# A fourth buffer for the experts' split weights, the inputs' low term a tile later, and tokens chosen by halves

## The edit

It does three things. (1) The split weights get a fourth buffer, and the terms of a tile are made four tiles ahead of their use, instead of three. (2) The low term of the next expert's inputs, which VectorE made right after their high term, is made after the low term of one more weight tile. (3) The affinities lie as 32 rows of 512: row s * 16 + e holds half s of the tokens for expert e. The 128 best of each half are found in the same 16 rounds. The lists of both halves, each also reversed, are turned into columns; position i of the first half's list is compared with position 127 - i of the second half's, and the larger of the two is taken, with its token. That gives the 128 best of both halves, in another order.

```diff
+CUT_W = (24576, 28672, 32768, 44032)
 STAGED = [8192 + 2048 * i for i in range(8)]
-GF_ROW, XS, XST, HID, CUT_W, HIDT, YE, XSF = 48128, 0, 2048, 6144, 24576, 36864, 40960, 43008
+GF_ROW, XS, XST, HID, HIDT, YE, XSF = 48128, 0, 2048, 6144, 36864, 40960, 43008
...
         self.work = self.view(47104, T)[0:NE, :]
+        self.halves_of = self.view(47104, T // 2)[0:2 * NE, :]
         self.aff = self.view(TOPK + 416, TT * NE).rearrange("p (t e) -> p t e", t=TT)
-        self.best = self.view(TOPK, CAP)[0:NE, :]
-        self.which = self.view(TOPK + 128, CAP).bitcast(U32)[0:NE, :]
-        self.which_f = self.view(TOPK + 256, CAP)[0:NE, :]
+        self.best = self.view(TOPK, CAP)[0:2 * NE, :]
+        self.which = self.view(TOPK + 128, CAP).bitcast(U32)[0:2 * NE, :]
+        self.which_f = self.view(TOPK + 256, CAP)[0:2 * NE, :]
+        self.best_back = self.view(TOPK + 672, CAP)[0:2 * NE, :]
+        self.which_back = self.view(TOPK + 800, CAP)[0:2 * NE, :]
+        self.choice = self.view(TOPK + 928, 8 * NE)
+        self.of_first, self.token = self.view(TOPK + 1056, NE), self.view(TOPK + 1072, NE)
...
-        self.expert_w = [self.split(f"expert_w{i}", CUT_W + 4096 * i, 2048) for i in range(3)]
+        self.expert_w = [self.split(f"expert_w{i}", at, 2048) for i, at in enumerate(CUT_W)]
...
+    place = lambda t: 2 * (t % (TT // 2)) + t // (TT // 2)
+    turns(pe, m, [(m.bank(0)[:, place(t) * NE:(place(t) + 1) * NE], m.work[:, t * P:(t + 1) * P]) for t in range(TT)]
           ).then_inc(*pe.done("logits_turned"))
     pe.hold(0, 1, "logits_shifted")
     pe.wait_ge(*at("affinity"))
-    pe.claim(0, 2)
-    turns(pe, m, [(m.bank(0, T)[0:NE, t * P:(t + 1) * P], m.aff[:, t, :]) for t in range(TT)]
-          ).then_inc(*pe.done("affinity_turned"))
-    pe.hold(0, 2, "affinity_rows")
+    pe.claim(0)
+    turns(pe, m, [(m.bank(0)[0:2 * NE, t * P:(t + 1) * P], m.aff[:, 2 * t:2 * t + 2, :].rearrange("p s e -> p (s e)"))
+                  for t in range(TT // 2)]).then_inc(*pe.done("affinity_turned"))
+    pe.hold(0, 1, "affinity_rows")
     pe.claim(2)
     pe.wait_ge(*at("which_float"))
-    turns(pe, m, [(m.bank(2)[:, 0:NE], m.best), (m.bank(2)[:, NE:2 * NE], m.which_f)]
-          ).then_inc(*pe.done("choice_turned"))
+    turns(pe, m, [(m.bank(2)[:, 2 * n * NE:2 * (n + 1) * NE], choice) for n, choice in enumerate(
+        (m.best, m.best_back, m.which_f, m.which_back))]).then_inc(*pe.done("choice_turned"))
     pe.hold(2, 1, "routed")
...
-    dve.e.tensor_copy(m.work, m.bank(0, T)[0:NE, :]).then_inc(*dve.done("affinity_rows"))
+    dve.e.tensor_copy(m.halves_of, m.bank(0)[0:2 * NE, :]).then_inc(*dve.done("affinity_rows"))
     for r in range(CAP // 8):
         eight = slice(8 * r, 8 * r + 8)
         dve.wait_ge(*dve.turn)
-        dve.e.max(m.best[:, eight], m.work).then_inc(*dve.done("best", r))
-        dve.wait_ge(*dve.turn)
-        dve.e.max_index(m.which[:, eight], m.best[:, eight], m.work).then_inc(*dve.done("which", r))
-        dve.wait_ge(*dve.turn)
-        dve.e.match_replace(m.work, m.best[:, eight], m.work, NEG).then_inc(*dve.done("taken", r))
+        dve.e.max(m.best[:, eight], m.halves_of).then_inc(*dve.done("best", r))
+        dve.wait_ge(*dve.turn)
+        dve.e.max_index(m.which[:, eight], m.best[:, eight], m.halves_of).then_inc(*dve.done("which", r))
+        dve.wait_ge(*dve.turn)
+        dve.e.match_replace(m.halves_of, m.best[:, eight], m.halves_of, NEG).then_inc(*dve.done("taken", r))
     dve.wait_ge(*dve.turn)
+    dve.e.tensor_copy(m.best_back, m.best[:, ::-1]).then_inc(*dve.done("turned_back", 0))
+    dve.e.tensor_copy(m.which_back, m.which[:, ::-1]).then_inc(*dve.done("turned_back", 1))
     dve.e.tensor_copy(m.which_f, m.which).then_inc(*dve.done("which_float"))
+
+
     dve.wait_ge(*at("choice_turned"))
-    dve.e.tensor_copy(m.gate, m.bank(2)[:, 0:NE]).then_inc(*dve.done("gate_columns"))
-    dve.e.tensor_copy(m.index, m.bank(2)[:, NE:2 * NE]).then_inc(*dve.done("routed"))
+    dve.e.tensor_copy(m.choice, m.bank(2, 8 * NE)).then_inc(*dve.done("routed"))
+    first, second = m.choice[:, 0:NE], m.choice[:, 3 * NE:4 * NE]
+    first_token, second_token = m.choice[:, 4 * NE:5 * NE], m.choice[:, 7 * NE:8 * NE]
+    dve.wait_ge(*dve.turn)
+    dve.e.tensor_tensor(m.gate, first, second, ALU.max).then_inc(*dve.done("gate_columns"))
+    dve.e.tensor_tensor(m.of_first, first, second, ALU.is_ge).then_inc(*dve.done("of_first"))
+    dve.e.tensor_scalar(second_token, second_token, float(T // 2), None, ALU.add).then_inc(*dve.done("token", 0))
+    dve.wait_ge(*dve.turn)
+    dve.e.tensor_tensor(m.token, first_token, second_token, ALU.subtract).then_inc(*dve.done("token", 1))
+    dve.wait_ge(*dve.turn)
+    dve.e.tensor_tensor(m.token, m.token, m.of_first, ALU.mult).then_inc(*dve.done("token", 2))
+    dve.wait_ge(*dve.turn)
+    dve.e.tensor_tensor(m.index, m.token, second_token, ALU.add).then_inc(*dve.done("index_columns"))
     dve.end("route")
...
+CUTS = 4
...
-    if n >= 3:
-        act.wait_ge(*m.at("expert_mm", n - 3))
+    if n >= CUTS:
+        act.wait_ge(*m.at("expert_mm", n - CUTS))
     act.wait_ge(*m.at(f"expert_in_{n % 8}", n))
-    act.e.activation(m.expert_w[n % 3].high, m.staged[n % 8], ACT.Copy).then_inc(*act.done("expert_high", n))
+    act.e.activation(m.expert_w[n % CUTS].high, m.staged[n % 8], ACT.Copy).then_inc(*act.done("expert_high", n))
...
-        lane.e.tensor_tensor(m.expert_w[n % 3].low, m.staged[n % 8], m.expert_w[n % 3].high.bitcast(F32), ALU.subtract
+        lane.e.tensor_tensor(m.expert_w[n % CUTS].low, m.staged[n % 8], m.expert_w[n % CUTS].high.bitcast(F32), ALU.subtract
...
-                    part("weight", x, 4 * c + 2 * n + r + 3)
+                    part("weight", x, 4 * c + 2 * n + r + CUTS)
             part("hidden", x, c)
             if c:
                 part("turn", x, c - 1)
@@ -1532,9 +1557,11 @@
                     part("inputs", x + 1, 0)
                 if x + 2 < NE:
                     part("gather", x + 2, 0)
+            if c == 3 and x + 1 < NE:
+                part("inputs_low", x + 1, 0)
             if c == 4:
                 part("turn", x, 3)
-            part("weight", x, 16 + c + 3)
+            part("weight", x, 16 + c + CUTS)
...
-                    w = m.expert_w[t % 3].rearrange("p (k n) -> p k n", k=4)
+                    w = m.expert_w[t % CUTS].rearrange("p (k n) -> p k n", k=4)
...
+        if kind == "inputs_low":
             dve.wait_ge(*at("inputs_high", x))
-            dve.wait_ge(*dve.turn)
+            dve.wait_ge(*at("inputs_dve", x, DT - 1))
             dve.e.tensor_tensor(m.xsT[i].low, m.xsF, m.xsT[i].high.bitcast(F32), ALU.subtract
                                 ).then_inc(*dve.done("inputs_low", x))
...
     experts_gone(m, dve)
-    for n in range(3):
+    for n in range(CUTS):
         low_expert_weight(m, dve, n)
     part("inputs", 0, 0)
+    part("inputs_low", 0, 0)
     expert_order(part)
...
-            pool.wait_ge(*at("routed"))
+            pool.wait_ge(*at("index_columns"))
```

More of the change, by code:

```diff
@@ L78 @@
     "dve_steps": ("row_scale", "ones", "masks", "one_more", "lb_max", "lb_first", "lb_second", "key_raw", "state_raw",
-                  "gate_sums", "branch_sum", "logits_peak", "affinity_sum", "best", "which", "taken", "gate_columns",
+                  "gate_sums", "branch_sum", "logits_peak", "affinity_sum", "best", "which", "taken", "gate_columns", "turned_back", "of_first", "token",
                   "query_gain", "heads_gained", "by_cosine", "by_sine", "roped_queries", "roped_keys", "rate_step",
@@ L95 @@
     "act_route": ("h2_ready", "affinity_exp"),
-    "dve_route": ("logits", "logits_shifted", "affinity", "affinity_rows", "which_float", "routed"),
+    "dve_route": ("logits", "logits_shifted", "affinity", "affinity_rows", "which_float", "routed", "index_columns"),
     "dve_residual": ("mixer_gained", "residual", "x_normed"),
@@ L1387, in pe_route @@
     pe.wait_ge(*at("logits"))
-    turns(pe, m, [(m.bank(0)[:, t * NE:(t + 1) * NE], m.work[:, t * P:(t + 1) * P]) for t in range(TT)]
+    place = lambda t: 2 * (t % (TT // 2)) + t // (TT // 2)
+    turns(pe, m, [(m.bank(0)[:, place(t) * NE:(place(t) + 1) * NE], m.work[:, t * P:(t + 1) * P]) for t in range(TT)]
           ).then_inc(*pe.done("logits_turned"))
@@ L1585, in pe_experts @@
             t = EXPERT_TILES * x + 16 + c
-            w = m.expert_w[t % 3].rearrange("p (k n) -> p k n", k=2)
+            w = m.expert_w[t % CUTS].rearrange("p (k n) -> p k n", k=2)
             pe.wait_ge(*at(f"expert_low_{low_lane(t)}", t))
```

## The computation

```python
def moe_expert_choice(h, router_w, w_gate, w_up, w_down):
    B_, T, _ = h.shape
    cap = CAPACITY_FACTOR * T // N_EXPERTS
    aff = jax.nn.softmax((h @ router_w).astype(jnp.float32), axis=-1)
    gate, idx = lax.top_k(jnp.swapaxes(aff, 1, 2), cap)
    bidx = jnp.arange(B_)[:, None, None]
    xs = h[bidx, idx]
    hid = jax.nn.silu(jnp.einsum('becd,edf->becf', xs, w_gate)) * jnp.einsum('becd,edf->becf', xs, w_up)
    ye = jnp.einsum('becf,efd->becd', hid, w_down) * gate[..., None].astype(h.dtype)
    return jnp.zeros_like(h).at[bidx, idx].add(ye)
```

## The kernel as it stood

| | before |
|---|---|
| median of 3 runs | 4043.77 us (4039.49 to 4045.77) |
| the profiled execution, and its span | 4041.66 us, 4040.3 us |
| mean granted TensorE clock | 0.955 |
| PE busy | 3582.8 us, 89% |
| DVE busy | 2129.4 us, 53% |
| ACT busy | 1565.0 us, 39% |
| POOL busy | 502.5 us, 12% |
| moved by DMA | 567.46 MB, mean 140 GB/s |

### Profiler output for the unedited kernel

How to read it: one execution, slowest core, us unless ns; L and a number is a source line. 1 busy time by engine, 2 the same in 40 slices (tenths; PEclk the granted TensorE clock), 3 DMA queues, 4 the chain that set the end, 5 groups by cost and what they waited for, 6 DMA issues and landing times. The chain is left out here.

```text
span 4040.3 us, 38227 instructions
## 1 busy us (share of the span) xinstructions
PE 3582.8 (89%) x16036; PEld 2690.2 (67%) x16036; DVE 2129.4 (53%) x2204; ACT 1565.0 (39%) x1553; POOL 502.5 (12%) x278
## 2 busy tenths in 40 slices
PE   6999889999993699999999999488598999999997
PEld 2466664368841577777777777366477787787786
DVE  1055552231224788888888888455886243232332
ACT  2011102231101567767677677326675232121221
POOL 0020110000000122222222222002300010010010
PEclk8999999999997899999999999799899999999999
DMA  5100004112041699999999999300101111111111
GB/s 200 47 22 11 16 6 140 42 37 89 27 151 63 239 342 369 347 349 359 353 353 364 346 360 327 121 16 11 42 1 42 32 47 53 42 47 47 47 47 63
DMA packets 316172, 567.46 MB, mean 140 GB/s; under 512 B 14829, under 2 KB 115169, under 8 KB 316001
## 3 DMA queue, kind: packets, MB, share of 16 engines
q1 hardware_dynamic: 311392, 548.24, 38.0%
q0 software_dynamic: 4608, 16.78, 1.7%
HBM read 539.81 MB, written 25.17 MB: 140 GB/s over the span
## 5 line engine op out<-in xcount | busy, mean ns | idle before, releaser
L1515 DVE TENSOR_TENSOR expert_w_low<-arena,expert_w_high 128x2048 fp32r<-128x2048 f32 x336 | 842.6, 2527 | 198.0 <-ACT expert_w_high L1508 197.4
L1508 ACT ACTIVATE expert_w_high<-arena 128x2048 fp32r<-128x2048 f32 x384 | 734.4, 1917 | 387.3 <-PE psum L401 320.9
L401 PE MATMUL psum<-expert_w_high,xsT_high 128*128 128x512 f32 x1024 | 406.7, 397 | 45.9 <-POOL expert_w_low L1515 40.7
L401 PE MATMUL psum<-expert_w_high,xsT_low 128*128 128x512 f32 x1024 | 400.3, 391 | 0.0
L401 PE MATMUL psum<-expert_w_low,xsT_high 128*128 128x512 f32 x1024 | 400.2, 391 | 0.0
L2565 DVE TENSOR_TENSOR ffn_w_low<-arena,ffn_w_high 128x1024 fp32r<-128x1024 f32 x72 | 88.3, 1226 | 531.7 <-ACT ffn_w_high L2559 531.7
L414 PE MATMUL psum<-ident,arena 128*128 128x128 f32 (+2 forms) x1330 | 189.0, 281 | 148.0 <-DVE arena L1449 63.6
L1515 POOL TENSOR_TENSOR expert_w_low<-arena,expert_w_high 128x2048 fp32r<-128x2048 f32 x48 | 223.8, 4663 | 739.7 <-ACT expert_w_high L1508 739.7
L401 PE MATMUL psum<-h3T_high,ffn_w_high 128*128 128x512 f32 x768 | 301.1, 392 | 13.6 <-DVE arena L2664 7.3
L401 PE MATMUL psum<-h3T_high,ffn_w_low 128*128 128x512 f32 x768 | 300.7, 392 | 0.0
L401 PE MATMUL psum<-h3T_low,ffn_w_high 128*128 128x512 f32 x768 | 300.4, 391 | 0.0
(11 more groups left out here) (328 smaller groups left out, 6256.8 us busy)
## 6 DMA issues: line engine op xcount, KB each, us to landing
arena<-in_expert_w_gate SPq DMA_DIRECT2D x128, 1024.0 KB, 7.6
arena<-in_expert_w_up SPq DMA_DIRECT2D x128, 1024.0 KB, 7.9
arena<-in_expert_w_down SPq DMA_DIRECT2D x128, 1024.0 KB, 8.5
arena<-in_ada_w SPq DMA_DIRECT2D x12, 2048.0 KB, 10.4
arena<-in_w_up SPq DMA_DIRECT2D x48, 512.0 KB, 3.7
arena<-in_w_in SPq DMA_DIRECT2D x44, 512.0 KB, 3.8
arena<-in_w_down SPq DMA_DIRECT2D x24, 512.0 KB, 3.7
arena<-in_x SPq DMA_DIRECT2D x4, 1024.0 KB, 16.0
```

Source lines behind the costliest of these rows:

```text
L401: mm = pe.e.matmul(out, x, y, start=(first and n == 0 and k == 0), stop=(last and n == len(pairs) - 1 and k == 2))
L1508: act.e.activation(m.expert_w[n % 3].high, m.staged[n % 8], ACT.Copy).then_inc(*act.done("expert_high", n))
L1515: lane.e.tensor_tensor(m.expert_w[n % 3].low, m.staged[n % 8], m.expert_w[n % 3].high.bitcast(F32), ALU.subtract).then_inc(*lane.done(f"ex ...
```

## Expected

The prediction took nearly full DMA engines to bound the experts, and the choice of tokens to be on the path before them. Sum: 4043.8 - 23 (choice) - 23 (experts) = 3998 us, range 3946 to 4020.

## Timing with the edit

Run time stayed within half a per cent, down by 0.27%.

| | before | after |
|---|---|---|
| median | 4043.15 us, 10 runs (4037.81 to 4045.93) | 4032.12 us, 10 runs (4028.88 to 4033.48) |
| ratio to before, 95% interval | | 0.9973, 0.9964 to 0.9982 |
| span of the profiled execution | 4040.3 us | 4027.6 us |
| mean granted TensorE clock | 0.955 | 0.945 |

The change takes 11 us off the kernel, 0.27%.

What follows compares the result with a forecast made beforehand.

Steps and rivals of the forecast that it cites:

- The choice of tokens: VectorE's 48 token-choosing passes: 0.52 us saved each, 25 us in all, less 2.5 us for the longer tail; about -23 us.
- The waits that the fourth buffer removes: Experts: TensorE's waits for low terms, 53.9 us for GpSimd's and 19.2 us for VectorE's, should go; 73 us on offer.
- The inputs' low term a tile later: Experts: moved behind a tile, to help remove TensorE's 19.2 us of waits for VectorE; counted within the 73 us.
- The full DMA engines: Experts: DMA engines, 0.98 busy at 352 GB/s, are nearly full; about 23 us gained, TensorE then waits for weights.
- lesser case: Experts: packets go faster with more of them queued, so all 73 us come: 3948 us; three chances in ten.

## Review

### Why the prediction was right in two steps and wrong in two

**The choice of tokens: right.** The prediction took 25 us off for 48 passes over half the width, and gave 2.5 back for the merging. The passes went from about 1.21 to 0.67 us. From the copy of the logits ahead of the choice to the first gather VectorE's path became 24.8 us shorter (26.3 us at the gather, of which 1.5 us were there before the choice), and with the choice by halves alone the kernel took 4016.7 us, against 4042.0 for the kernel before beside it. That is 25 us, where 23 were forecast. The longer tail cost less than the 2.5 us put down for it: from the end of the last pass to the first gather it was 1.9 us before and 3.5 us after.

**The waits that the fourth buffer removes: right, once it stands alone.** Before, TensorE waited 53.9 us for GpSimd's low terms and 19.2 us for VectorE's, and 73 us were said to be on offer. With four buffers and the inputs' low term at its old place the kernel took 3949.8 us, 66.9 us less than with three. Not all of the waits went: 15.5 us for GpSimd's low terms stayed. So 57.5 us of listed waits were removed and 66.9 us came of it; where the other 9 came from isn't shown.

**The inputs' low term a tile later: wrong, and the main cause of the outcome.** This is the move of the low term of the next expert's inputs behind one more weight tile. The prediction counted it as part of the gain, put its cost at nothing, and didn't ask what the instruction would then stand beside, and what would stand behind it. With four buffers the move costs 82.4 us (4032.1 against 3949.8 us), more than the fourth buffer brings. It happens in three links:

- The move and the fourth buffer together put the instruction beside GpSimd's low term of the expert's tile 23, the last of its 24. Both read two operands from SBUF. VectorE's instruction, the later of the two, was held until 1.1 us after GpSimd's end: 5.58 us instead of 1.23. With that tile made by VectorE instead, the instruction took 1.22 us in the same place, and the kernel 3979.8 us, 52.3 us less. The kernel before already showed it: two weight terms of VectorE's, the first beside a tile of GpSimd's that ended at 1962.91, took 6.28 us instead of twice 2.29. The Trainium skill has this on its page "SBUF — State Buffer", section "Who interferes with whom": a VectorE instruction with two inputs in SBUF contends with a GpSimd instruction that reads SBUF; the ports that the two share are an exclusive lock, and the order of issue decides who blocks. This case's trace agrees: VectorE's started 0.35 us after GpSimd's and was the one held. It also agrees on the other half, that one SBUF input doesn't contend: the hidden low term reads PSUM and SBUF, and took 0.69 us beside a running tile of GpSimd's, from 1945.37 us in the kernel with the low term put back.

```profile
1944.93 4.93 POOL L1540 TENSOR_TENSOR expert_w_low<-arena,expert_w_high 128x2048 fp32r<-128x2048 f32 x1 [17.95 <-ACT expert_w_high L1533]
```

```profile
1945.37 0.69 DVE L1683 TENSOR_TENSOR hidT_low<-psum,hidT_high 128x512 fp32r<-128x512 f32 x1
```

```profile
1958.32 4.59 POOL L1515 TENSOR_TENSOR expert_w_low<-arena,expert_w_high 128x2048 fp32r<-128x2048 f32 x1 [6.41 <-ACT expert_w_high L1508]
```

```profile
1960.98 6.28 DVE L1515 TENSOR_TENSOR expert_w_low<-arena,expert_w_high 128x2048 fp32r<-128x2048 f32 x2 [2.54 <-ACT expert_w_high L1508]
```

- The low term of the hidden activations stands behind the held one in VectorE's order, and TensorE needs it next. It waited 4.8 us, 15 times, 71.3 us in all. With the held instruction moved behind the hidden low term, it was still held (4.97 us), but that wait was gone and the kernel took 3967.0 us.
- TensorE's clock falls with the wait. Before, with waits of at most 1.3 us for low terms from 1500 to 2300 us, the clock was 1.00 there. After the change it had a mean of 0.74 over the stall, was at 0.50 for the first 4.1 us behind it, and at 0.95 over those 800 us. Ten matmuls 0.43 us apart instead of 0.23 cost 2.0 us for each expert.

So an expert lost 4.6 us of old waits (73.1 over 16) and got 4.8 us of a new wait and 2.0 of half clock. It took 75.1 us instead of 74.1. The sum gives 2.2 us more where 1.0 was measured. About 0.4 us of the difference is an old cost that the waits don't list: behind each of the four short waits of an expert the second matmul started 0.33 to 0.34 us after the first instead of 0.23. The rest isn't accounted for. One such place, before:

```profile
1987.22 0.50 PE L401 MATMUL psum<-expert_w_high,xsT_high 128*128 128x512 f32 x1 [1.24 <-POOL expert_w_low L1515]
1987.55 0.40 PE L401 MATMUL psum<-expert_w_high,xsT_low 128*128 128x512 f32 x1
1987.79 0.39 PE L401 MATMUL psum<-expert_w_low,xsT_high 128*128 128x512 f32 x1
```

**A part of the later low term's cost has nothing to do with GpSimd.** With three buffers the late low term was held by nothing and took 1.22 us, and the kernel was still 19.4 us slower for it. At its old place it filled part of 2.93 us in which VectorE otherwise waited for ScalarE; at the new one it comes between weight tiles, ahead of the hidden low term, and TensorE waited 1.0 us for that, 15 times.

**The full DMA engines: wrong.** The prediction read a busy share of 0.98 at 352 GB/s as nearly full, and cut the 73 us on offer to 23 for it. The row that it pointed at, 1630 to 1830 us, has 0.97, and its own working would then have given 35 us and a forecast of 3986 us. The share isn't the limit in either case. Its lesser case, with three chances in ten, let the packets go faster and gave 3948 us; that is the time of the kernel with four buffers and the low term put back (3949.8 us). There the DMA engines moved 377 GB/s at a share of 1.02, and the terms' first step, on ScalarE, waited for TensorE and for no weight's transfer. Since the share can go past 1, packets must overlap in it, and a share near 1 doesn't tell how near the limit is. The landing times in the page of before pointed that way: 7.6 to 8.5 us for a tile, with a tile of 1.05 MB every 3.0 us at 355 GB/s, are fewer than three of the eight slots under way, where transfers that hold up the rest would have taken up most of them. That last reading is argued, not tested. The Trainium skill's page "DMA: Bandwidth & Descriptors", section "Where 436 GB/s comes from", names about 358 GB/s, half of a stack's 716 for each of two cores, as HBM's limit for a core. The 377 GB/s measured with four buffers and the low term put back don't agree: here, where the kernel runs on one core, that isn't the limit.

The two wrong steps had opposite signs. Without the DMA step the forecast would have been 3948 us, and the miss 84 us instead of 34. That the forecast came within 34 us is luck.

### What to carry to other kernels

Before an instruction is moved by one place in an engine's order, write down what will run beside it and what waits behind it: here 1.2 us of work for each expert, moved by one tile, cost 82 us over 15 of them. Two engines that each look half idle can still stop each other. The page of before had the sign of it: VectorE's weight terms took 2.53 us in the mean, while the median in the trace is 2.29, since some were already held beside GpSimd's. A DMA busy share near 1 is no proof of full engines; how long the transfers take to land, against how far ahead they are issued, looked like the better sign here, though it wasn't tested.

### What the runs showed of the hardware that was not expected

- GpSimd held a two-input VectorE instruction for the whole of its own: 5.58 us instead of 1.22, ending 1.1 us after GpSimd's end.
- One stall of 4.8 us in otherwise unbroken matmuls was followed by a granted clock of 0.50 for 4.1 us. Waits of 0.8 to 1.3 us, four for each expert, left it at 1.00. One stall of 2.6 us for each expert, in the kernel whose tile 23 VectorE makes, went with a mean clock of 0.98 and of 1.00 in turn, 72.40 and 70.96 us for an expert; behind the wait that ended at 1965.9 us the clock was 0.50 for 2.1 us. Why only every other expert isn't known.
- 16 DMA engines moved 377 GB/s over 800 us, at a busy share of 1.02.
- GpSimd's instruction that adds a result back took 7.78 us instead of 3.37 in the two fastest kernels (3949.8 and 3967.0 us). VectorE made three weight terms without a break beside it there, in 6.68 us, against 6.92 us with short gaps in the kernel after. The cause of the longer instruction wasn't tested.
